# A macaron SwiGLU block: pooling weights folded into the output projection, and another order of loads and norms

### What is the reference?

```python
def reference(x, ...):                      # x: (4, 4096, 1024) float32, D_FF = 2816
    x = x + 0.5 * swiglu(rms_norm(x, norm_ffn1), w_gate, w_up, w_down)
    h = rms_norm(x, norm_mix)
    proj = h @ w_in                         # v, gate_b, gate_c (512 each), u (512)
    y_a = gate_b * causal_depthwise_conv(gate_c * v, conv_w)
    pooled = multiscale_pool_minus_self(u)  # trailing means over 2, 4, 8, 16 frames, minus u
    y_b = einsum("bsgc,gcd->bsgd", pooled, pool_w) * pool_scale   # 4 groups of 128
    x = x + concatenate([y_a, y_b]) @ w_out
    x = x + 0.5 * swiglu(rms_norm(x, norm_ffn2), ...)
    return rms_norm(x, norm_final)
```

### What was edited?

The pooling weights, scaled by pool_scale, are multiplied on the chip into the lower half of w_out (eight products of 512 columns, copied to rows 18 to 21 of the hidden buffer, while the first two tiles go through the input projection). The output projection then reads the pooled groups directly, and its slabs are cut by rows, the lower half for the fold and the upper half for the convolution. The folded weights are written to memory once and read back for tiles C, D and E. At the start the first slab waits for one piece of x, tile A's squares and norm come ahead of B1's squares, which move into the first gate/up work, and seven unread products run on a zeroed buffer. Tiles D and E are loaded by the weight queue during the second group's gate/up work, each normalised behind a given product.

```diff
-WO_ORDER = (0, 1, 2, 4, 5, 6, 3, 7)
+WO_ROWS = (8, 9, 10, 11, 0, 1, 2, 3)
+FOLD = 18
...
-NSQ = 6
-NWARM = 8
-GATE = 1
+NSQ = 8
+NWARM = 7
+GATE = 0
...
                     for kc in range(DC):
+                        if kc == 5 and halfway:
+                            halfway()
...
-        def pool_mm(t, g):
-            W = t.W
-            bank = float_bank()
-            mm_group(bank, W, [(poolw[:, g, :], hid_ap(t, 8 + g))], hid_reg(t, 8 + g) + [("poolw",)], name="poolmm",
-                     floating=True)
-            S.add("act", lambda e, t=t, g=g, bank=bank, W=W: e.mul(out=hid_ap(t, 4 + g), in_=banks[bank][:, 0:W],
-                                                                 mul=pscale[:, g:g + 1]),
-                  reads=[("ps", bank), ("c_pscale",)], writes=hid_reg(t, 4 + g), name="yb", cost=ns_act(W))
...
+        def fold_part(slot, n):
...
+            g, half = n // 2, n % 2
             bank = float_bank()
+            lo = g * 1024 + half * 512
+            mm_group(bank, 512, [(poolw[:, g, :], ring[:, slot, lo:lo + 512])], [("poolw",)] + ring_reg(slot), name="fold")
+            S.add("act", lambda e: e.copy(out=hid[:, FOLD + g, half * 512:half * 512 + 512], in_=banks[bank][:, :]),
+                  reads=[("ps", bank)], writes=fold_reg(g, half), name="foldcopy", cost=ns_act(512))
...
+                        if folds and early and todo < 8 and 3 * g + q > 0:
+                            fold_part(slot_p, todo)
+                            todo += 1
...
+                S.add("sp", lambda e: e.dma_start(out=fold[:, :, :], in_=hid[:, FOLD:FOLD + 4, 0:1024]),
...
+        def w_out(tiles, folded, after):
+
+            slot_m = None if folded else load_fold()
+            slot_c = load_slab(("wo", "conv"))
...
-        def norm_by_pe(t, bank, late):
-
-            W = t.W
+        def norm_by_pe(t, late, behind=()):
+
+            W, bank = t.W, float_bank()
...
-                      reads=[("sq", i), ("ones",)], writes=[("ps", bank)], name="ss", cost=ns_pe(W), floating=True)
+                      reads=[("sq", i), ("ones",)], writes=[("ps", bank)], name="ss", cost=ns_pe(W))
...
-        last = norm_by_pe(A, float_bank(), -30000.0)
+        norm_by_pe(A, -30000.0)
+        a_norm = [[op for op in S.all if op.name == "exp"][-1]]
+
         for k in range(NWARM):
-            S.add("pe", lambda pe: pe.matmul(banks[NROT - 1][:, :], lhsT=ones[:, :], rhs=sq[:, last, :], start=True, stop=True),
-                  reads=[("sq", last), ("ones",)], writes=[("ps", NROT - 1)], name="warm", cost=430.0)
-        norm_by_pe(B1, float_bank(), -20000.0)
-        table(AF.Silu, "silu", rstd_reg(B1))
+            S.add("pe", lambda pe: pe.matmul(banks[NROT - 1][:, :], lhsT=ones[:, :], rhs=acc[:, 0:WMAX], start=True, stop=True),
+                  reads=[("acc", "a"), ("ones",)], writes=[("ps", NROT - 1)], name="warm", cost=300.0)
+
+        def norm_b1():
+            norm_by_pe(B1, -20000.0, behind=a_norm)
+            table(AF.Silu, "silu", rstd_reg(B1))
+
...
-            gu_work(s, get_slab(("gu", 1, s)), t, nf)
+            gu_work(s, get_slab(("gu", 1, s)), t, nf, halfway=norm_b1 if n == 0 else None)
...
-        w_in([A, B])
-        w_out([A, B], lambda t: norm_finish(t, G_FFN2))
+        w_in([A, B], folds=True)
+        w_out([A, B], True, lambda t: norm_finish(t, G_FFN2))
...
-        def end1(t):
-            norm_finish(t, G_FINAL, final=True, step=800.0)
-            if t is A:
-                load_x(Dt, 4)
-                load_x(E, 4)
+        def last_product():
+            return [[op for op in S.all if op.name == "gu"][-1]]
+
+        def hook_d():
+            load_x(Dt, 4, "pool")
+            initial_norm(Dt, late=6000.0, step=300.0, behind=marks["D"])
+
         initial_norm(C)
-        down(2, [A, B], end1)
-        gateup(1, [C, Dt, E], 5, hooks={1: lambda: initial_norm(Dt, late=15000.0, step=300.0), 2: lambda: initial_norm(E, late=33000.0, step=300.0)})
+        down(2, [A, B], lambda t: norm_finish(t, G_FINAL, final=True, step=(300.0 if t is A else 800.0)))
+        gateup(1, [C, Dt, E], 5, hooks={
+            2: lambda: marks.update(D=last_product()), 3: hook_d, 4: lambda: load_x(E, 4, "pool"),
+            5: lambda: initial_norm(E, late=6000.0, step=300.0, behind=last_product())})
```

More of the change, by code:

```diff
@@ L64, in _slab_table @@
         put(("win", j), 8 * 384)
-    for s in range(2):
-        put(("wo", s), 8 * 512)
+    for s in ("conv", "pool"):
+        put(("wo", s), 4 * 1024)
     return tab, off
@@ L99, in _build_wstream @@
     wo = kview(np.asarray(inp["w_out"][0]))
-    for s in range(2):
+    for k, s in enumerate(("conv", "pool")):
         off, n = SLABS[("wo", s)]
-        w[:, off:off + n] = wo[:, :, 512 * s:512 * (s + 1)].reshape(128, n)
+        w[:, off:off + n] = wo[:, 4 * k:4 * (k + 1), :].reshape(128, n)
     return w
@@ L329, in build_program @@
     poolw_d = nc.dram_tensor("poolw", [128, 4, 128], F32, kind="ExternalInput").ap()
+    fold = nc.dram_tensor("fold", [128, 4, 1024], BF16, kind="Internal").ap()
     outT = nc.dram_tensor("outT", [128, DC * TOK], F32, kind="ExternalOutput").ap()
@@ L471, in mm_one, with norm_accum @@
                 reads=reads, writes=[("ps", bank)], name=name + "1", cost=ns_pe(W))
-        def norm_accum(t, c, short=False, late=0.0):
+        def norm_accum(t, c, short=False, late=0.0, behind=()):
             W = t.W
@@ L483, in norm_accum @@
             S.add("act", lambda e, i=i, t=t, c=c: e.activation(out=like_x(t, sq[:, i, 0:t.W]), in_=x_ap(t, c), func=AF.Square),
-                  reads=x_reg(t, c), writes=[("sq", i)], name="sq", cost=ns_act(W))
+                  reads=x_reg(t, c), writes=[("sq", i)], name="sq", cost=ns_act(W), extra_deps=behind)
             t.sq.append(i)
@@ L563, in gu_l, with gu_work @@
             return ring[:, slot, o:o + 128]
-        def gu_work(s, slot, t, nf):
+        def gu_work(s, slot, t, nf, halfway=None):
             fi = 0
@@ L692, in conv, with fold_reg, w_in @@
                 reads=[("t1", tb), ("silu", si)], writes=hid_reg(t, j), name="ya", cost=ns_dve(W))
-        def pool_mm(t, g):
-            W = t.W
+        def fold_part(slot, n):
+            g, half = n // 2, n % 2
             bank = float_bank()
-            mm_group(bank, W, [(poolw[:, g, :], hid_ap(t, 8 + g))], hid_reg(t, 8 + g) + [("poolw",)], name="poolmm",
-                     floating=True)
-            S.add("act", lambda e, t=t, g=g, bank=bank, W=W: e.mul(out=hid_ap(t, 4 + g), in_=banks[bank][:, 0:W],
-                                                                 mul=pscale[:, g:g + 1]),
-                  reads=[("ps", bank), ("c_pscale",)], writes=hid_reg(t, 4 + g), name="yb", cost=ns_act(W))
-        def w_in(tiles):
+            lo = g * 1024 + half * 512
+            mm_group(bank, 512, [(poolw[:, g, :], ring[:, slot, lo:lo + 512])], [("poolw",)] + ring_reg(slot), name="fold")
+            S.add("act", lambda e: e.copy(out=hid[:, FOLD + g, half * 512:half * 512 + 512], in_=banks[bank][:, :]),
+                  reads=[("ps", bank)], writes=fold_reg(g, half), name="foldcopy", cost=ns_act(512))
+        def fold_reg(g, half):
+            return [("hid", FOLD + g, p) for p in HPIECES[half]]
+        def w_in(tiles, folds=False):
             slot_u = load_slab(("win", "u"))
             slots_j = [load_slab(("win", j)) for j in range(4)]
+            slot_p = load_slab(("wo", "pool")) if folds else None
+            todo = 0
             def u_work(t, g):
@@ L711, in u_work @@
                 pooling(t, g, bank)
-                pool_mm(t, g)
             for t in tiles:
@@ L732, in w_in, with load_fold, weights @@
                 del slab_slot[("win", j)]
-        def w_out(tiles, after):
-            slots = [load_slab(("wo", 0)), load_slab(("wo", 1))]
+            if folds:
+                del slab_slot[("wo", "pool")]
+                S.add("sp", lambda e: e.dma_start(out=fold[:, :, :], in_=hid[:, FOLD:FOLD + 4, 0:1024]),
+                      reads=[r for g in range(4) for h in range(2) for r in fold_reg(g, h)], writes=[("fold",)],
+                      dma_key=("fold", 0), name="stfold", nbytes=128 * 8192)
+        def load_fold():
+            slot = nxt("slot", NSLOT)
+            assert slot not in slab_slot.values()
+            slab_slot["fold"] = slot
+            S.add("pool", lambda e: e.dma_start(out=ring[:, slot, :], in_=fold[:, :, :].rearrange("p g n -> p (g n)")),
+                  reads=[("fold",)], writes=ring_reg(slot), dma_key=("ring", slot, 0), name="ldfold", nbytes=128 * 8192)
+            return slot
+        def w_out(tiles, folded, after):
+            slot_m = None if folded else load_fold()
+            slot_c = load_slab(("wo", "conv"))
+            def weights(o, row):
+                if row < 4:
+                    return ring[:, slot_c, row * 1024 + o * 128:row * 1024 + o * 128 + 128], ring_reg(slot_c)
+                g = row - 8
+                if folded:
```

(58 more changed lines are left out.)

### What did one profiled run look like?

How to read it: one execution, slowest core, us unless ns; L and a number is a source line. 1 busy time by engine, 2 the same in 40 slices (tenths; PEclk the granted TensorE clock), 3 DMA queues, 4 the chain that set the end, 5 groups by cost and what they waited for, 6 DMA issues and landing times.

```text
span 1121.9 us, 17512 instructions; the slowest of 8 cores (1119.8 to 1121.9 us)
## 1 busy us (share of the span) xinstructions
PE 1101.5 (98%) x6400; PEld 625.9 (56%) x6400; DVE 413.5 (37%) x810; ACT 312.7 (28%) x648; POOL 54.2 (5%) x106
## 2 busy tenths in 40 slices
PE   5999999999999999999999999999999999999997
PEld 2654444444444444444446766675676676666656
DVE  3421112248773123132435222222877732222226
ACT  4411111125433114111225211112355421112123
POOL 3000000000000000000000000000000000000000
PEclk9999999999999999999999999999999999999998
DMA  9993221752762645326492762215708717322123
GB/s 188 186 153 70 53 52 26 117 83 40 120 108 38 116 76 131 55 41 111 84 210 100 117 124 52 53 28 91 123 1 131 134 30 122 64 53 53 27 53 151
DMA packets 20242, 99.93 MB, mean 89 GB/s; under 512 B 2752, under 2 KB 2880, under 8 KB 14144
## 3 DMA queue, kind: packets, MB, share of 16 engines
q0 software_dynamic: 14688, 82.98, 43.8%
q1 hardware_dynamic: 5040, 15.31, 4.0%
q10 hardware_dynamic: 432, 0.54, 0.1%
HBM read 172.32 MB, written 8.42 MB: 161 GB/s over the span
## 4 chain that ended last, share of the span: by engine, by line
PE 97%; DMA 2%; ACT 0%; DVE 0%; issue 0%; DVEq 0%; SPq 0%; ACTq 0%; POOLq 0%
PE ps L461 88%; PE ps L469 9%; DMA ring<-wst 1%; DMA xs<-xT 1%; PE ps L509 0%; DVE xs L527 0%; ACT sq L483 0%; ACT L516 0%; ACT rstd L516 0%; DVE acc L500 0%; DVEq L862 0%; DVE hb L533 0%; ACT rstd L519 0%; DVE xs L614 0%; ACT sq L478 0%
## 5 line engine op out<-in xcount | busy, mean ns | idle before, releaser
L461 PE MATMUL ps<-hb,ring 128*128 128x512 bf16 (+2 forms) x3800 | 653.0, 334 | 0.0
L461 PEld LDWEIGHTS ps<-hb,ring 128*128 128x128 bf16 x3800 | 371.7, 98 | 275.0
L461 PE MATMUL ps<-hid,ring 128*128 128x512 bf16 (+2 forms) x1864 | 337.5, 343 | 0.0
L557 DVE TENSOR_TENSOR hid<-silu,ps 128x512 bf16<-128x512 f32 (+2 forms) x226 | 128.5, 571 | 414.7 <-PE ps L461 380.3
L461 PEld LDWEIGHTS ps<-hid,ring 128*128 128x128 bf16 x1864 | 182.4, 98 | 152.7
L554 ACT ACTIVATE silu<-ps 128x512 f32<-128x512 f32 (+2 forms) x226 | 113.3, 504 | 438.1 <-PE ps L461 400.5
L483 ACT ACTIVATE sq<-xs 128x512 bf16<-128x512 f32 (+2 forms) x151 | 76.9, 527 | 274.6 <-DVE xs L614 236.6
L614 DVE SCALAR_TENSOR_TENSOR xs<-ps,xs 128x512 f32<-128x512 f32 (+2 forms) x80 | 46.9, 586 | 164.0 <-PE ps L461 160.4
L442 POOL DMA_DIRECT2D ring<-wst x99 | 52.5, 540 | 1016.7 <-PE ps L461 802.3
L469 PE MATMUL ps<-hb,ring 128*128 128x512 bf16 (+2 forms) x456 | 80.9, 331 | 2.4 <-DMA ring<-wst 1.3
L533 DVE SCALAR_TENSOR_TENSOR hb<-xs,gains_sb,rstd 128x512 bf16<-128x512 f32 (+2 forms) x128 | 70.8, 614 | 30.5 <-ACT rstd L519 30.5
(11 more groups left out here) (46 smaller groups left out, 200.5 us busy)
## 6 DMA issues: line engine op xcount, KB each, us to landing
ring<-wst POOLq DMA_DIRECT2D x47, 1024.0 KB, 12.5
ring<-wst POOLq DMA_DIRECT2D x32, 704.0 KB, 7.0
xs<-xT SPq DMA_DIRECT2D x12, 512.0 KB, 10.1
ring<-wst POOLq DMA_DIRECT2D x8, 768.0 KB, 10.5
outT<-xs SPq DMA_DIRECT2D x12, 512.0 KB, 8.5
ring<-wst POOLq DMA_DIRECT2D x12, 256.0 KB, 14.9
xs<-xT SPq DMA_DIRECT2D x2, 528.0 KB, 10.2
outT<-xs SPq DMA_DIRECT2D x4, 264.0 KB, 2.1
```

Of the source, the lines that this page charges most:

```text
L461: ins = pe.matmul(banks[bank][:, 0:W], lhsT=l, rhs=r, start=(i == 0), stop=(i == n - 1))
L557: S.add("dve", lambda e, si=si, bu=bu, W=W, t=t, f=f: e.tensor_tensor(out=hid_ap(t, f), in0=silu[:, si, 0:W], in1=banks[bu][:, 0:W], op=AL ...
```

### How long did it take before?

| what | value |
|---|---|
| time, median of 2 executions | 1174.5 us (1124.03 and 1224.98) |
| profiled execution, its time | 1124.0 us |
| its span on the slowest core | 1121.9 us (cores 1119.8 to 1121.9) |
| TensorE busy | 1101.5 us, 98% |
| VectorE, ScalarE busy | 413.5 us (37%), 312.7 us (28%) |
| TensorE busy in 0 to 20 us | 8.4 us |
| TensorE busy in 20 to 500 us | 480.0 us |
| TensorE busy in 500 to 600 us | 98.98 us |
| TensorE busy in 600 to 1100 us | 499.87 us |
| TensorE busy in 1100 to 1122 us | 14.3 us |
| share of time the transfer engines are busy, 10 to 20 us | 0.98 |

### Faster or slower?

Run time stayed within half a per cent, up by 0.35%.

The kernel after the change takes 1128.06 us (median of 9 runs; the kernel before 1124.15 us in the same comparison), a ratio of 1.0035 with a 95% interval of 1.0024 to 1.0046: slower by about 3.9 us, outside the predicted range. The profiled execution took 1129.29 us, its span on the slowest core is 1127.7 us. Runs disturbed on one die are left out of every ratio.

What follows compares the result with a forecast made beforehand. The prediction took TensorE to bound the kernel, busy from about 20 to 1100 us. From 1124.0 us, -1.8 (fold), -0.9 (start) and -0.7 (last tile's wait) sum to -3.4, giving 1120.6 us, range 1117.5 to 1124.5.

Steps and rivals of the forecast that it cites:

- With that tile's x and norm beside the running products most of it should go: TensorE's 0.9 us wait for the last tile's normalised chunks would mostly go: -0.7 us.
- The start: First gate/up product, at 19.49 us before, would run near 18.6 as the first slab goes out earlier: -0.9 us.
- The fold: In the body, twenty pooling products (3.5 us) leave TensorE and eight folding products (1.7 us) come: net -1.8 us.
- The strongest other way: At the start, shared transfers end tile A's norm 3 us later, fold copies hold TensorE some 3 us: near 1127 us.

### Why was the prediction wrong?

The prediction was 1120.6 us (1117.5 to 1124.5), a gain of 3.4 us in three terms; the kernel became 3.9 us slower. The main cause is the loading of the second group's last tiles, D and E, in the weight queue. With those loads and their norms put back alone (tile A's last norm, ahead of them, spread out again with them), the kernel took 0.9996 of the time before (0.9986 to 1.0007) instead of 1.0035.

**The step that failed** was "With that tile's x and norm beside the running products most of it should go". It valued the new place of the load at 0.7 us less: it counted what the late chunks of tile D (the tile meant there) cost and did not ask what stands behind x in its new queue. That queue also carries the weight slabs, in order, and D's x must wait there for the stores of tile A, whose buffer it takes. On the slowest core the two slabs that had gone out at 553.2 and 557.9 us went out at 567.5 and 569.1; the latter landed 27.7 us later, TensorE stood for 4.8 us, and then ran 32 products in 9.79 us instead of 7.07, at a granted clock of 0.50 for most of them, 2.7 us more. Together 7.5 us; less the gain told next, the stretch grew by 5.2 us there. With the loads back in their old queue the slabs went out at 552.9 and 557.7 us, and no product waited for them. The Trainium skill, "DMA: Bandwidth & Descriptors", section "Anatomy of one DMA — SWDGE (gpsimd) path", says that the transfer engines do not wait on semaphores: a wait is held by the engine that issues, before it sends the transfer off. The trace agrees: GpSimd's queue sent nothing for 14.75 us until 565.64.

**The same term was also mis-sized the other way.** The waits showed 0.9 us for the tile's chunks, and the forecast took 0.7 of it. Where the new loads came in time the stretch fell from 566.20 to 563.75 us, 2.45 us. Timelines of TensorE at tile D's first 32 products, before:

```profile
596.98 0.87 PE L469 MATMUL ps<-hb,ring 128*128 128x264 bf16 x4
598.07 0.39 PE L469 MATMUL ps<-hb,ring 128*128 128x264 bf16 x2 [0.22 <-DVE hb L533]
...
600.50 2.59 PE L469 MATMUL ps<-hb,ring 128*128 128x264 bf16 x20
602.92 14.56 PE L461 MATMUL ps<-hb,ring 128*128 128x264 bf16 x128
```

and after:

```profile
606.57 3.76 PE L472 MATMUL ps<-hb,ring 128*128 128x264 bf16 x32
610.16 1.06 PE L464 MATMUL ps<-hb,ring 128*128 128x264 bf16 x8
```

The block took 602.92 - 596.98 = 5.94 us before and 610.16 - 606.57 = 3.59 after. Each pair of products waited for one chunk of x, but only 0.22 us of each gap is shown as idle, because a product counts as busy until its modelled end.

**The order in the queue was only part of it.** With the two slabs put ahead of D's x (the build-time scheduler then also put D's sum product 32 products later), both went out at 553 and 558, and TensorE's wait for them vanished; the time fell to 1.0005, 3.4 us and not 7. On the slowest core the stores of tiles A and B then took a median of 16.1 us to land (11.5 on the same core of the changed kernel), D's x went out at 575 and TensorE waited 2.7 us for D's sum of squares. Stores, x and slabs all fall between 550 and 595 us, where the transfer engines are busy nearly throughout (a share of 1.0 from 592 to 598 us).

**The start: the wrong sign.** The prediction put the first product near 18.6 us and booked -0.9 us. Tile A's last pieces of x, expected 1.5 us later, came 1.4 us earlier on the slowest core, and the product came at 15.99 there, better than that, and yet the start ended later on every core, by 2.3 us on average in these executions (its last block of 32 products began at 52.20 us, before at 49.94). The step that failed is to value the start by its first product: the slab's second and later quarters had not come, and TensorE waited 0.8 and 2.3 us for them. The half tile's eight sum products, five of which used to run in idle time, now stood in TensorE's order behind those waits, and its chunks came at 26.05, so that its products were paced by them (from 28.24 us on the weight loads come in pairs, 0.40 us apart, and a chunk takes 0.41 us): 76 products took 14.12 us, and 44 of 512 and 32 of 256 columns are 44 x 0.216 + 32 x 0.109 = 13.0 us at the pace of the undisturbed stretches (64 products of 512 columns in 13.81 us, 32 of 256 in 3.49). With the start alone put back, the block came at 49.55 us and the time fell by 2.6 us, to 1.0012. Whether the early slab or the order weighs more is open: with only the first slab held back again for the second piece of x the block came at 50.2 to 50.4 us on four cores and at 52.1 to 55.7 on the others, on average at 52.20 as with the whole change.

**The costs of start and loads do not add up.** The start put back alone gave 2.6 us and the loads alone 4.4, but both together 4.7 (1.0035 to 0.9993; the last two were timed on another chip than the first, against the kernel before there): beside the old loads the new start cost 0.3 us, which the intervals do not tell from none. Nor is the start's 2.3 us a fixed sum. In the profiled executions of three kernels with the new start the block began at 52.20, 50.99 and 50.78 us on average, and of four with the old one at 49.35 to 49.94. That a late start makes the later waits longer would fit, but was not shown.

**The fold: right.** It was forecast at -1.8 us. Its gain lies in the second group, since in the first eight products went and eight came. From tile E's first gate/up products before the mixer to those behind it every core is 1.40 to 1.76 us shorter, -1.75 where nothing else waits, which is the twelve pooling products of C, D and E at full pace (4 x 0.216 + 4 x 0.112 + 4 x 0.109 us). With the fold alone kept the kernel measured 0.9993 (0.9982 to 1.0004), so the times by themselves leave the gain open; the copies on ScalarE held nothing (the stretch that holds the first group stayed at 566.2 us).

**The strongest other way** was named as the sharing of transfers at the start with copies holding TensorE, at 1127 us. The time came close by luck: tile A's norm was not 3 us late (its first chunk began at 14.99 on the slowest core, before at 16.48, and at most 0.6 us later than before on any core), and the copies cost nothing.

### What carries over to other kernels?

Before a load is moved into another queue, list what stands behind it there and what it has to wait for: a transfer that waits for a buffer holds up every later one of that queue, and where the transfer engines have no room left, one that goes first can make another late (here the stores, 16.1 us to land instead of 11.5). Value an earlier start by the last transfer that its products need, not by the first product. A short idle wait at products that each need a new chunk can stand for more than its length (here 0.9 us shown for 2.35 us lost), so compare the block's whole time with its time at full pace.

### What was not expected?

The two cores of a pair (0 and 1, 2 and 3, ...) did not lose alike. In the profiled execution of the changed kernel the core of each pair that left the start later waited for the slab (3.4 to 4.8 us) and its neighbour waited 0 to 1.2 us. With the start alone put back, again one core of each pair waited (2.8, 2.7, 4.6 and 4.0 us), each time the one that left the start later, and its neighbour not at all. So in both the core that was 0.5 to 2.3 us behind paid several more. The spans of all ten executions of the changed kernel show the same in 38 of their 40 pairs: one core at 1120.5 us or less, the other at 1123.2 or more; in one pair both took 1126 us, in one 1122.9 and 1126.2. The Trainium skill, "Trainium Architecture — The Big Picture", section "The hierarchy (trn2)", says that two NeuronCores share one HBM stack, NC0 with NC1 and so on. The two profiled executions agree in that it is one of each such pair; that the shared stack is what makes the later one wait longer was only argued and not tried.

A wait can cost twice: after 4.8 us without products the granted clock was 0.50 for some 6 us, which cost another 2.7 us. It need not: of two cores that both stood for 3.4 us one, core 0, fell to 0.50, while the other, core 6, stayed at 1.00 and ran its next block of products in 7.07 us. Why the two differ is open.
